# Cross stage of a one-core hybrid decoder kernel: the router's products with its weights held and the tokens moving, the logits turned back one chunk later

## The chip, the core and the metric

The kernel runs on one NeuronCore of a Trainium2 chip. The metric is device time in microseconds (us) of the whole program, the median of several runs. Engines are called as in the profile: PE is TensorE's matmuls and PEld its loads of the held (stationary) operand, DVE is VectorE, ACT is ScalarE, POOL is GpSimd, and SP issues DMAs.

## What is computed

One decoder layer over 2048 tokens of width 1024: a mixer of three parts, a cross attention over 256 memory tokens, and a mixture of 32 experts in 4 groups. The part that the change touches is the router of the mixture, which sees the normalised tokens and gives 4 group logits and 32 expert logits for each of them:

```python
h = h + cross_attend(rmsnorm(h, norm_cross_g[i]), mn, w_cq[i], w_ck[i], w_cv[i], w_co[i])
xn = rmsnorm(h, norm_ffn_g[i]).reshape(b * L, d)          # 2048 x 1024
glog = xn @ w_rg + b_rg                                   # 2048 x 4
elog = (xn @ w_re + b_re).reshape(T, MOE_GROUPS, EXPERTS_PER_GROUP)   # 2048 x 32
```

All of it is float32; the argmax and the top 2 of these logits choose the experts.

## The kernel before

The program is a row of stages, each a block that all engines leave together: the mixer's projections and mixers, the cross stage, the route stage, the experts and the last norm. The tables of the route stage are loaded after the cross stage has been left by every engine.

The cross stage (`cross_and_router`) works on 16 chunks of 128 tokens in a software pipeline of 19 steps. In step i TensorE does, in this order written out by hand: `turn_hn(i-1)`, `out(i)`, `turn_probs(i-2)`, `scores(i-1, 0)`, `turn_cat(i+1)`, `scores(i-1, 1)`, `turn_xn(i-3)`, `cross(i-2, 0)`, `router(i-3)`, `cross(i-2, 1)`. The large products take float16 pairs (`products`, line 110: 24 or 18 matmuls of 128x512 for each half of an output). The four `turn` calls are transposes of 128x1024 float32 (line 1576), which all use the same two PSUM banks, TB; ACT and DVE take the result out of them, and the next turn waits until that is done.

The router (`router`, line 1634) is 8 float32 matmuls for each chunk, one for each 128 rows of the weights. It holds the turned tokens `xnT_c` (128x128) and moves the router weights `w_route` (128x36 of the 4 + 32 columns), and sums in the first 36 columns of `TB[0]`: 128 tokens by 36 logits. A float32 matmul stands in the trace as two passes, each a load and a matmul. DVE (`logits_of`, line 1509) waits for the last of them and adds the bias into `logits`. The next turn of TensorE waits on `logits_taken`, since it writes the same bank. In the last step, 18, only `turn_xn(15)` and `router(15)` are left.

Other places of the program that the prediction reads: line 1614 is the float32 part of the out projection; lines 632, 633, 638 and 643 are small float32 products of the mixers; lines 1219 to 1221 are float32 products 128 wide on both sides; line 1168 is a transpose of 16 rows. Line 638 writes 64 partitions of PSUM, partitions 0 to 63 and 64 to 127 in turn, and the others here write 128.

For every matmul the built program names the part of TensorE's array that it uses, rows by columns. For all of these it is 128x128, but for line 638 (128x64, at column 0 and at column 64 in turn) and line 1168 (32x128).

Of the kernel before, what the change touches and what calls it, by code (L numbers as in the profile page):

```python
# [21 lines left out]
ALU = mybir.AluOpType  # L22
# [3 lines left out]
P = 128  # L26
D = 1024
KT = D // P
T = 2048
NCH = T // P  # L30
# [1220 lines left out]
def cross_and_router(nc, env, dram, score_w, values_t, logits):  # L1251


    with ExitStack() as ctx:
        def sb(name, shape, dt=F32):
            return ctx.enter_context(nc.sbuf_tensor(name, shape, dt))

        sem = nc.alloc_semaphore
        NR = NGR + NE
        wo_s, wo_f = sb("w_out_s", [P, 2, KS, D], F16), sb("w_out_f", [P, KT - KS, D])  # L1260
        wc = sb("w_probs", [P, 2, KT, D], F16)
        wr, br = sb("w_route", [P, KT, NR]), sb("b_route", [P, NR])
# [9 lines left out]
        xnT = sb("xnT_c", [P, KT, P])  # L1272
        heads = [sb("w_co_rows", [P, 2, D])[:, :, :], HH[:, NHR - 2:, :]]
        o_rooms = [X[:, :, :], XN[:, 0:2, :], Pm[:, :, :, :].rearrange("p i h m -> p i (h m)")]
        ss, ms, rs = (sb(n, [P, 2, NCH]) for n in ("ss_c", "ms_c", "rs_c"))
        nm, sm = sb("nm", [P, NCH, CH]), sb("sm", [P, NCH, CH])
        bank = [ctx.enter_context(nc.psum_tensor(f"bankC{i}", [P, 512], F32)) for i in range(8)]
        OB, SB, CB, TB = bank[0:2], bank[2:4], bank[4:6], bank[6:8]
# [6 lines left out]
        o_done, s_done, y_done, r_done = sem("out_products"), sem("scores_done"), sem("cross_products"), sem("router_done")  # L1285
        res1, res2, sq, msd, rsd = sem("out_added"), sem("cross_added"), sem("c_squares"), sem("c_mean"), sem("c_rstd")
        xs, xns, p_max, p_exp, p_ready, lg = sem("x_scaled"), sem("xn_scaled"), sem("scores_max"), sem("scores_exp"), sem("probs_ready"), sem("logits_taken")
        h_st, x_st = [sem(f"h_stored{i}") for i in range(NHR)], [sem(f"xn_stored{i}") for i in range(NXR)]
        dve_c = sem("dve_steps_c")
        ctx.enter_context(nc.allow_non_contiguous_dma(reason="gains by rows, loaded once"))  # L1290
# [161 lines left out]
        def _(dve):  # L1452
# [19 lines left out]
            def add2(c, j):  # L1472
                dve.wait_ge(y_done, 2 * c + j + 1)
                hh = H[c % NHR][:, j * 512:(j + 1) * 512]
                dve.scalar_tensor_tensor(hh, CB[j][:, :], 1.0 / (P_SCALE * V_SCALE), hh, ALU.mult, ALU.add).then_inc(res2, 1)
# [30 lines left out]

            def logits_of(c):
                dve.wait_ge(r_done, c + 1)
                dve.tensor_tensor(logits[:, c, :], TB[0][:, 0:NR], br[:, :], ALU.add).then_inc(lg, 1)

            def probs_weights(h):
                for n in range(4 * h, 4 * h + 4):
# [19 lines left out]
            @steps  # L1532
            def _(i):
                if on(i - 1):
                    rest("hn", i - 1, hnT, N_SCALE)
                if on(i - 3):
                    mean(1, i - 3)
                    scale_xn(i - 3)
                if on(i):
                    add1(i, 0)  # L1540
                    add1(i, 1)
                if on(i - 2):
                    rest("p", i - 2, pT, P_SCALE)
                if on(i):
                    mean(0, i)
                if on(i - 1):
                    top(i - 1, 0)
                if on(i):
                    scale_x(i)
                if on(i + 1):  # L1550
                    rest("cat", i + 1, catT, O_SCALE)
                if on(i - 1):
                    top(i - 1, 1)
                    probs(i - 1)
                if on(i - 2):
                    add2(i - 2, 0)
                if on(i - 3):
                    logits_of(i - 3)
                if on(i - 2):
                    add2(i - 2, 1)  # L1560

        @block.tensor
        def _(pe):
            def turn(kind, c, src):

                n = at[kind, c]
                for j in range(2):
                    if n:
                        pe.wait_ge(t_hi, 2 * n + j - 1)
                        if TURNS[n - 1][0] != "xn":  # L1570
                            pe.wait_ge(t_lo, 2 * rests_until[n] + j - 1)
                        elif j == 0:
                            pe.wait_ge(lg, TURNS[n - 1][1] + 1)
                    for k in range(4):
                        kt = 4 * j + k
                        ins = pe.transpose(TB[j][:, k * P:(k + 1) * P], src[:, kt * P:(kt + 1) * P], ident[:, :])
                    ins.then_inc(turned, 1)

            def turn_cat(c):
                pe.wait_ge(c_ld[c % NCR], c // NCR * 16 + 16)  # L1580
                turn("cat", c, C[c % NCR])

            def turn_hn(c):
                pe.wait_ge(xs, c + 1)
                turn("hn", c, X[:, c % 2, :])

            def turn_probs(c):
                pe.wait_ge(p_ready, c + 1)
                turn("p", c, Pm[:, c % 2, :, :].rearrange("p h m -> p (h m)"))

            def turn_xn(c):
                pe.wait_ge(xns, c + 1)
                turn("xn", c, XN[:, c % NXR, :])

            def taken(kind, c):
                n = at[kind, c]
                pe.wait_ge(t_hi, 2 * n + 2)
                pe.wait_ge(t_lo, 2 * rests_until[n] + 2)

            def parts(t, n, cols=slice(None)):  # L1600
                return [[t[:, h, k, cols] for k in range(n)] for h in range(2)]

            def out(c):
                taken("cat", c)
                if c == 0:
                    pe.wait_ge(wo_lo, KS // 2)
                    pe.wait_ge(f_ld, 16)
                for j in range(2):
                    if c:
                        pe.wait_ge(res1, 2 * c + j - 1)  # L1610
                    jj = slice(j * 512, (j + 1) * 512)
                    products(pe, OB[j][:, :], parts(catT, KS), parts(wo_s, KS, jj), stop=False)
                    for k in range(KT - KS):
                        ins = pe.matmul(OB[j][:, :], s5T[:, k, :], wo_f[:, k, jj], start=False, stop=(k == KT - KS - 1))
                    ins.then_inc(o_done, 1)

            def scores(c, j):
                if j == 0:
                    taken("hn", c)
                if c:  # L1620
                    pe.wait_ge(p_exp, CH * (c - 1) + 2 * j + 2)
                products(pe, SB[j][:, :], parts(hnT, KT), parts(score_w, KT, slice(j * 512, (j + 1) * 512))).then_inc(s_done, 1)

            def cross(c, j):
                if j == 0:
                    taken("p", c)
                if c:
                    pe.wait_ge(res2, 2 * c + j - 1)
                products(pe, CB[j][:, :], parts(pT, KT), parts(wc, KT, slice(j * 512, (j + 1) * 512))).then_inc(y_done, 1)

            def router(c):
                pe.wait_ge(t_hi, 2 * at["xn", c] + 2)
                for kt in range(KT):
                    ins = pe.matmul(TB[0][:, 0:NR], xnT[:, kt, :], wr[:, kt, :], start=(kt == 0), stop=(kt == KT - 1))
                ins.then_inc(r_done, 1)

            def probs_weights(h):
                pe.wait_ge(hd_ld[h % 2], h // 2 * 16 + 16)
                for m in range(MT):
                    for j in range(2):  # L1640
                        n = 4 * h + 2 * m + j
                        if n >= 2:
                            pe.wait_ge(vw_lo, n - 1)
                        for e in range(2):
                            ins = pe.matmul(CB[j][:, :], values_t[:, 2 * h + e, m * P:(m + 1) * P], heads[h % 2][:, e, j * 512:(j + 1) * 512], start=(e == 0), stop=(e == 1))
                        ins.then_inc(vw_done, 1)

            pe.wait_ge(ld, 16)
            probs_weights(0)
            turn_cat(0)  # L1650
            probs_weights(1)
            probs_weights(2)
            probs_weights(3)
            pe.wait_ge(vw_lo, 4 * CH)
            pe.wait_ge(ld, 112)

            @steps
            def _(i):
                if on(i - 1):
                    turn_hn(i - 1)  # L1660
                if on(i):
                    out(i)
                if on(i - 2):
                    turn_probs(i - 2)
                if on(i - 1):
                    scores(i - 1, 0)
                if on(i + 1):
                    turn_cat(i + 1)
                if on(i - 1):
                    scores(i - 1, 1)  # L1670
                if on(i - 3):
                    turn_xn(i - 3)
                if on(i - 2):
                    cross(i - 2, 0)
                if on(i - 3):
                    router(i - 3)
                if on(i - 2):
                    cross(i - 2, 1)

# [707 lines left out]
```

## Time and profile before

| | |
|---|---|
| median of 3 runs | 2793.03 us (2789.65 to 2793.56) |
| profiled execution, its own time | 2793.76 us |
| span of the profiled execution | 2791.8 us |
| busy, whole span: PE / PEld / DVE / ACT / POOL | 86% / 49% / 49% / 33% / 12% |
| the cross stage in the span | about 1190 to 1820.5 us |
| PE busy in the cross stage from 1300 to 1700 us | 100%, at the full clock |

The span reaches from the first to the last instruction; the execution's own time is 1.96 us longer. In a row of the profile such as `PE L1634 MATMUL bankC<-w_route,xnT_c 128*128 128x36 f32 x16`, the tile after the arrow's first name is the moving operand and the second is the held one; 128*128 are the rows that are summed over and the columns held, and 128x36 is the moving operand, 36 columns. A matmul's recorded duration reaches past the start of the next one, so that the pace is read from starts. TensorE has two clocks, 2.4 GHz (granted share 1.00) and 1.2 GHz (0.50).

### The profile page before, as it was taken

What the parts mean: (1) busy time and instruction counts of PE and PEld (TensorE: products, weight loads), DVE (VectorE), ACT (ScalarE), POOL (GpSimd) and SP (SyncE); (2) the same over time, 40 slices, a digit from 0 to 9 for tenths busy, and PEclk for the clock granted to TensorE, in tenths of its full rate; (3) what the DMA queues carried; (4) which work ended last, traced back from release to release, by engine and by line L of the source; (5) the groups of instructions that cost most, each with busy time, mean ns of one, the idle gap of its engine ahead of it and who ended that gap; (6) DMA issues with size and microseconds to landing.
All of it is one profiled execution on the core that took longest, in us unless ns stands there. A gap on an engine that the chain in (4) does not pass through costs nothing. (4 is left out here: it accounts for less than half of the span.)

```text
span 2791.8 us, 35217 instructions
## 1 busy us (share of the span) xinstructions
PE 2395.2 (86%) x12015; PEld 1372.2 (49%) x12016; DVE 1369.8 (49%) x1909; ACT 931.9 (33%) x1354; POOL 332.5 (12%) x277
## 2 busy tenths in 40 slices
PE   1987987987984888689999999827999999999981
PEld 1455456455453777445555555413544444444440
DVE  4425435435334755433333333265755577677733
ACT  4221221221121122322222222114655566666633
POOL 0003013013013000000000000001222121122212
PEclk9987987987986899899999999958999999999995
DMA  7001001000001410421111110037987899999947
GB/s 237 17 23 40 14 23 51 3 23 24 1 8 46 161 46 23 158 87 46 52 55 61 61 53 31 39 128 244 345 250 250 280 318 344 340 340 306 340 124 263
DMA packets 151376, 366.71 MB, mean 131 GB/s; under 512 B 24672, under 2 KB 30176, under 8 KB 151008
## 3 DMA queue, kind: packets, MB, share of 16 engines
q1 hardware_dynamic: 137440, 314.85, 30.9%
q0 software_dynamic: 13824, 50.34, 7.5%
q8 instruction: 74, 1.21, 0.2%
q14 instruction: 38, 0.31, 0.0%
HBM read 303.82 MB, written 61.34 MB: 131 GB/s over the span
## 5 line engine op out<-in xcount | busy, mean ns | idle before, releaser
L110 PE MATMUL bankA<-wi,hnT 128*128 128x512 f16 (+1 forms) x1536 | 292.5, 354 | 0.0
L110 PE MATMUL bankE<-wg,xT 128*128 128x512 f16 x1152 | 262.4, 386 | 25.7 <-DVE xT L2157 21.5
L110 PE MATMUL bankE<-wd,hT 128*128 128x512 f16 x1152 | 256.5, 379 | 1.6 <-DVE hT L2162 1.6
L110 PE MATMUL bankE<-wu,xT 128*128 128x512 f16 x1152 | 257.7, 381 | 0.0
L110 PEld LDWEIGHTS bankA<-wi,hnT 128*128 128x128 f16 x1536 | 150.1, 98 | 142.5
L110 PEld LDWEIGHTS bankE<-wg,xT 128*128 128x128 f16 x1152 | 114.0, 99 | 166.2 <-issue 34.3
L110 PEld LDWEIGHTS bankE<-wd,hT 128*128 128x128 f16 x1152 | 112.6, 98 | 137.6 <-issue 1.9
L110 PEld LDWEIGHTS bankE<-wu,xT 128*128 128x128 f16 x1152 | 113.1, 98 | 126.4 <-issue 1.6
L110 PE MATMUL bankA<-hnT,wi 128*128 128x512 f16 x768 | 168.2, 382 | 7.3 <-DVE hnT L421 7.3
L110 PE MATMUL bankC<-w_probs,probsT 128*128 128x512 f16 x768 | 172.2, 381 | 0.0
L110 PE MATMUL bankC<-score_w,hnT_c 128*128 128x512 f16 x768 | 170.7, 379 | 0.0
L2139 DVE SCALAR_TENSOR_TENSOR wg<-w_rows,wg 128x2048 f16<-128x2048 f32 x64 | 143.8, 2287 | 31.9 <-ACT wg L2024 30.9
L2139 DVE SCALAR_TENSOR_TENSOR wd<-w_rows,wd 128x2048 f16<-128x2048 f32 x64 | 144.3, 2288 | 25.0 <-ACT wd L2024 25.0
L2139 DVE SCALAR_TENSOR_TENSOR wu<-w_rows,wu 128x2048 f16<-128x2048 f32 x64 | 144.3, 2286 | 14.9 <-ACT wu L2024 14.8
L1978 POOL DMA_INDIRECT xr<-scratch_xn_scr,rows_from x48 | 84.7, 1764 | 493.9 <-PE bankE L2208 439.2
L2024 ACT ACTIVATE wg<-w_rows 128x2048 f16<-128x2048 f32 x64 | 119.0, 1904 | 55.2 <-DMA w_rows<-in_w_gate 35.0
L2024 ACT ACTIVATE wd<-w_rows 128x2048 f16<-128x2048 f32 x64 | 119.8, 1905 | 35.7 <-issue 26.1
L110 PE MATMUL bankC<-w_out_s,catT 128*128 128x512 f16 x576 | 129.6, 379 | 1.4 <-DVE w_probs L1516 1.4
L2024 ACT ACTIVATE wu<-w_rows 128x2048 f16<-128x2048 f32 x64 | 119.4, 1898 | 26.8 <-DMA w_rows<-in_w_up 26.8
L110 PEld LDWEIGHTS bankA<-hnT,wi 128*128 128x128 f16 x768 | 75.2, 98 | 99.5 <-DVE hnT L421 8.4
L2162 DVE SCALAR_TENSOR_TENSOR hT<-bankE,hT 128x512 f16<-128x512 f32 x48 | 32.9, 686 | 184.9 <-ACT hT L2055 184.9
L1376 POOL TENSOR_TENSOR rs_c<-ms_c,nhalf_c 128x1 f32<-128x1 f32 x32 | 17.6, 550 | 884.2 <-DVE ms_c L1479 884.2
(400 smaller groups left out, 3459.1 us busy)
## 6 DMA issues: line engine op xcount, KB each, us to landing
w_rows<-in_w_gate SPq DMA_DIRECT2D x64, 1024.0 KB, 7.8
w_rows<-in_w_up SPq DMA_DIRECT2D x64, 1024.0 KB, 11.1
w_rows<-in_w_down SPq DMA_DIRECT2D x64, 1024.0 KB, 11.3
xg<-in_x SPq DMA_DIRECT2D x4, 2048.0 KB, 9.2
cat_t<-scratch_cat SPq DMA_DIRECT2D x16, 512.0 KB, 4.8
Hc<-in_x SPq DMA_DIRECT2D x16, 512.0 KB, 5.2
scratch_ybuf<-Hc SPq DMA_DIRECT2D x16, 512.0 KB, 2.6
scratch_xn_scr<-XNc SPq DMA_DIRECT2D x16, 512.0 KB, 3.0
```

The source lines that it names most:

```text
L110: ins = pe.matmul(o, a[x][k], b[y][k], start=start and k == 0 and j == 0, stop=stop and k == n - 1 and j == 2)
L1376: pool.tensor_tensor(rs[:, k, c:c + 1], ms[:, k, c:c + 1], nhalf[:, 0:1], ALU.pow).then_inc(rsd, 1)
L1978: pool.indirect_dma_start(xr[b % HB][:, :], None, dram["xn_scr"], bass.IndirectOffsetOnAxis(ap=rows_from[:, b:b + 1], axis=0)).then_inc(x_ ...
L2024: act.activation(place(p, slot, 0), room(p), ACT.Copy, scale=W_SCALE).then_inc(done, 1)
L2139: dve.scalar_tensor_tensor(place(p, slot, 1), room(p), W_SCALE, place(p, slot, 0), ALU.mult, ALU.subtract).then_inc(done, 1)
L2162: dve.scalar_tensor_tensor(hT[i][:, 1, :, :], bank[4][:, :].rearrange("p (k n) -> p k n", k=FT), H_SCALE, hT[i][:, 0, :, :], ALU.mult, ALU ...
```

## The change

The router's operands change places: the weights are held (128x36) and the turned tokens move (128x128). The sum is then turned, 36 logits by 128 tokens, in partitions 0 to 35 of `TB[0]`. DVE copies it to a new tile `logits_turned` (two buffers), and TensorE transposes it back to 128 tokens by 36 in columns 128 to 163 of the same bank, right behind the router's products of the next chunk. DVE adds the bias from there. The semaphore `logits_turned_taken` (lgt) is new. At the end one more call of each stands for the last chunk.

```diff
             def logits_of(c):
                 dve.wait_ge(r_done, c + 1)
-                dve.tensor_tensor(logits[:, c, :], TB[0][:, 0:NR], br[:, :], ALU.add).then_inc(lg, 1)
+                if c < NCH:
+                    dve.tensor_copy(lgT[:, c % 2, :], TB[0][0:NR, 0:P]).then_inc(lgt, 1)
+                if c:
+                    dve.tensor_tensor(logits[:, c - 1, :], TB[0][:, P:P + NR], br[:, :], ALU.add).then_inc(lg, 1)
...
                     add2(i - 2, 1)
+            logits_of(NCH)
...
                         elif j == 0:
-                            pe.wait_ge(lg, TURNS[n - 1][1] + 1)
+                            pe.wait_ge(lgt, TURNS[n - 1][1] + 1)
+                            pe.wait_ge(lg, TURNS[n - 1][1])
...
             def router(c):
-                pe.wait_ge(t_hi, 2 * at["xn", c] + 2)
-                for kt in range(KT):
-                    ins = pe.matmul(TB[0][:, 0:NR], xnT[:, kt, :], wr[:, kt, :], start=(kt == 0), stop=(kt == KT - 1))
+                if c < NCH:
+                    pe.wait_ge(t_hi, 2 * at["xn", c] + 2)
+                    for kt in range(KT):
+                        ins = pe.matmul(TB[0][0:NR, 0:P], wr[:, kt, :], xnT[:, kt, :], start=(kt == 0), stop=(kt == KT - 1))
+                if c:
+                    pe.wait_ge(lgt, c)
+                    ins = pe.transpose(TB[0][:, P:P + NR], lgT[:, (c - 1) % 2, :], ident[0:NR, 0:NR])
                 ins.then_inc(r_done, 1)
...
                     cross(i - 2, 1)
+            pe.wait_ge(lg, NCH - 1)
+            router(NCH)
```

In the built program the part of the array named for the router's products goes from 128x128 to 128x64, and the new transpose has 64x128. Everything around them has 128x128.

How the instructions move on TensorE, in the last two steps of the stage (XNc are the normalised tokens, Pm the probabilities, cst_c the identity). Before:

```order
L1576 MATMUL bankC<-cst_c,XNc 128x128 x8
L110 MATMUL bankC<-w_probs,probsT 128x512 x24
L1634 MATMUL bankC<-w_route,xnT_c 128x36 x8
L110 MATMUL bankC<-w_probs,probsT 128x512 x24
L1576 MATMUL bankC<-cst_c,XNc 128x128 x8
L1634 MATMUL bankC<-w_route,xnT_c 128x36 x8
L1254 UNCONDITIONAL_BRANCH
```

And of the change:

```order
L1583 MATMUL bankC<-cst_c,XNc 128x128 x8
L110 MATMUL bankC<-w_probs,probsT 128x512 x24
L1642 MATMUL bankC<-xnT_c,w_route 36x128 x8
L1645 MATMUL bankC<-cst_c,logits_turned 128x36
L110 MATMUL bankC<-w_probs,probsT 128x512 x24
L1583 MATMUL bankC<-cst_c,XNc 128x128 x8
L1642 MATMUL bankC<-xnT_c,w_route 36x128 x8
L1645 MATMUL bankC<-cst_c,logits_turned 128x36 x2
L1254 UNCONDITIONAL_BRANCH
```

The products stay where they were; a transpose stands behind each chunk's products but the first's, and the last chunk has a second one, which turns its own logits.

DVE at the same place (Hc is the residual). Before:

```order
L1475 SCALAR_TENSOR_TENSOR Hc<-bankC,Hc 128x512
L1509 TENSOR_TENSOR logits<-bankC,b_route 128x36
L1475 SCALAR_TENSOR_TENSOR Hc<-bankC,Hc 128x512
L1479 TENSOR_SCALAR ms_c<-ss_c 128x1
L1492 SCALAR_TENSOR_TENSOR XNc<-Hc,rs_c,g_ffn 128x1024
L1509 TENSOR_TENSOR logits<-bankC,b_route 128x36
L1254 UNCONDITIONAL_BRANCH
```

And of the change:

```order
L1477 SCALAR_TENSOR_TENSOR Hc<-bankC,Hc 128x512
L1512 COPY logits_turned<-bankC 36x128
L1514 TENSOR_TENSOR logits<-bankC,b_route 128x36
L1477 SCALAR_TENSOR_TENSOR Hc<-bankC,Hc 128x512
L1481 TENSOR_SCALAR ms_c<-ss_c 128x1
L1494 SCALAR_TENSOR_TENSOR XNc<-Hc,rs_c,g_ffn 128x1024
L1512 COPY logits_turned<-bankC 36x128
L1514 TENSOR_TENSOR logits<-bankC,b_route 128x36 x2
L1254 UNCONDITIONAL_BRANCH
```

Each chunk now has a copy of 36x128 ahead of the add, and at the end two adds follow the last copy, the second of which waits for the last transpose.

## Rows read from the trace of the kernel before

**Rows 1.** Busy time by stretch, cross stage; x counts instructions, then granted clock.
```profile
1300.00:1400.00 100.00, 100.00 (x513) 53.85 (x512) 33.16 (x59) 22.74 (x59) 2.75 (x5) 1.00 0.15 53
...
1700.00:1820.00 120.00, 110.23 (x564) 61.37 (x561) 33.72 (x59) 25.40 (x61) 3.29 (x6) 0.96 0.09 36
```

**Rows 2.** Timeline of PE, within one chunk's period: start, us, engine, line, instructions.
```profile
1583.54 1.88 PE L1614 MATMUL bankC<-w_out_f,s5T 128*128 128x512 f32 x4
1585.25 4.05 PE L110 MATMUL bankC<-w_out_s,catT 128*128 128x512 f16 x18
...
1602.96 1.04 PE L1576 MATMUL bankC<-cst_c,XNc 128*128 128x128 f32 x8
1603.84 5.34 PE L110 MATMUL bankC<-w_probs,probsT 128*128 128x512 f16 x24
```

**Rows 3.** Timeline around one router call, all engines.
```profile
1608.80 0.38 PE L110 MATMUL bankC<-w_probs,probsT 128*128 128x512 f16 x1
1608.80 1.97 PEld L1634 LDWEIGHTS bankC<-w_route,xnT_c 128*128 128x128 f32 x16
1609.01 1.87 PE L1634 MATMUL bankC<-w_route,xnT_c 128*128 128x36 f32 x16
...
1610.72 0.60 PE L110 MATMUL bankC<-w_probs,probsT 128*128 128x512 f16 x2
1610.92 0.20 DVE L1509 TENSOR_TENSOR logits<-bankC,b_route 128x36 f32<-128x36 f32 x1 [1.01 <-PE bankC L1634]
```

**Rows 4.** Timeline of PE, the next chunk's router call.
```profile
1646.14 0.42 PE L1634 MATMUL bankC<-w_route,xnT_c 128*128 128x36 f32 x3
```

**Rows 5.** Timeline of PE in the mixers, passes with 128 columns on both sides.
```profile
1120.16 0.39 PE L1219 MATMUL bankB<-Tm,s_big 128*128 128x128 f32 x2
...
1120.83 0.39 PE L1219 MATMUL bankB<-Tm,s_big 128*128 128x128 f32 x2
```

**Rows 6.** Timelines of PE and PEld around line 638, first and last of 16 places.
```profile
199.17 0.28 PE L633 MATMUL bankA<-S_r,qz 128*128 128x64 f32 x1
...
199.38 0.32 PEld L638 LDWEIGHTS bankA<-vb,qr 128*64 128x64 f32 x8
...
875.57 0.28 PE L633 MATMUL bankA<-S_r,qz 128*128 128x64 f32 x1
...
875.77 0.32 PEld L638 LDWEIGHTS bankA<-vb,qr 128*64 128x64 f32 x8
...
876.00 0.22 PE L638 MATMUL bankA<-vb,qr 128*64 128x64 f32 x1
...
876.15 0.30 PEld L643 LDWEIGHTS bankA<-hnT,E 128*128 128x128 f32 x2
```

**Rows 7.** Timeline of PE and PEld, transpose of 16 rows ahead of full ones, at 1.2 GHz.
```profile
913.33 0.28 PEld L1168 LDWEIGHTS bankB<-cst_b,anat 16*128 16x128 f32 x2 [35.31 <-DMA wglu<-in_s_w_glu]
...
913.65 0.71 PEld L1172 LDWEIGHTS bankB<-cst_b,cnat 128*128 128x128 f32 x4
```

**Rows 8.** Timeline of the end of the stage and the start of the next.
```profile
1813.98 0.32 SPq L1361 DMA_DIRECT2D scratch_xn_scr<-XNc  x1
...
1816.67 3.49 PEld L1634 LDWEIGHTS bankC<-w_route,xnT_c 128*128 128x128 f32 x16 [1.09 <-ACT xnT_c L1387]
...
1820.33 0.20 DVE L1509 TENSOR_TENSOR logits<-bankC,b_route 128x36 f32<-128x36 f32 x1 [6.38 <-PE bankC L1634]
1820.81 0.34 SPq L1732 DMA_DIRECT2D cst_r<-in_cst  x1
...
1823.90 0.22 DVE L1752 TENSOR_REDUCE c<-logits 128x16 f32<-128x64 f32 x1 [2.25 <-DMA cst_r<-in_cst]
```

**Rows 9.** Busy time by stretch, the last router call; the last but two number is the clock.
```profile
1816.60:1820.30 3.70, 3.63 (x16) 3.49 (x16) 0.00 (x0) 0.02 (x1) 0.00 (x0) 0.50 0.00 0
```

**Rows 10.** Groups of DVE in the stage, a read of PSUM 512 wide.
```profile
L1475 DVE SCALAR_TENSOR_TENSOR Hc<-bankC,Hc 128x512 f32<-128x512 f32 x32 | 22.1, 691 | 125.6 <-PE bankC L110 125.6
```

**Rows 11.** Issues of DMA, median us from issue to landing.
```profile
scratch_xn_scr<-XNc SPq DMA_DIRECT2D x16, 512.0 KB, 3.0
```

More of the change, by code:

```diff
@@ L1275, in cross_and_router @@
         ss, ms, rs = (sb(n, [P, 2, NCH]) for n in ("ss_c", "ms_c", "rs_c"))
+        lgT = sb("logits_turned", [NR, 2, P])
         nm, sm = sb("nm", [P, NCH, CH]), sb("sm", [P, NCH, CH])
@@ L1287, in cross_and_router @@
         xs, xns, p_max, p_exp, p_ready, lg = sem("x_scaled"), sem("xn_scaled"), sem("scores_max"), sem("scores_exp"), sem("probs_ready"), sem("logits_taken")
+        lgt = sem("logits_turned_taken")
         h_st, x_st = [sem(f"h_stored{i}") for i in range(NHR)], [sem(f"xn_stored{i}") for i in range(NXR)]
```

## The prediction

> **What bounds the kernel now.** I read the busy time by stretch first, to see which engine fills the cross stage: from 1300 to 1400 us TensorE is busy 100% of the time at the full clock, DVE a third of it, and only in the last 120 us does TensorE lose ten to waits [rows 1]. Next the timeline of TensorE inside one chunk. Its groups stand end to end, with no releaser behind any of them [rows 2], and the router of the next chunk starts at 1646.14, 37.12 us after that of this chunk at 1609.01 [rows 3, 4]. So the stage is TensorE's issue order: what router costs in TensorE time goes onto the end for every chunk, and nothing covers it. The timeline around one router call gives its price: the first pass starts at 1609.01, the next float16 product at 1610.72, which is 1.71 us for 16 passes, 0.107 each [rows 3]. The load of the first one starts at 1608.80, together with the float16 matmul ahead of it, so it is hidden [rows 3]. Last the end of the stage, where the only cover could be the store of the last tokens: it is issued at 1813.98 and such a store lands after 3.0 us, about 1817.0 [rows 8, 11], while DVE's last add ends at 1820.53 and the next stage's table is asked for at 1820.81 [rows 8]. What the end gains or loses is passed on in full, since DVE then waits for that table until 1823.90 [rows 8].
>
> **What one pass is limited by.** A float32 pass streams its moving columns at 0.84 ns each: line 1614 takes 1.71 us (1583.54 to 1585.25) for four passes of 512, 0.428 us each [rows 2]. That makes 0.030 us for 36 columns, 0.054 for 64 and 0.107 for 128. The router streams only 36 and yet takes 0.107, so a load of 128 float32 columns is its bound, and stream and load go on side by side. After the change the held operand has 36 columns (0.03 us if it goes by columns) and the moving one 128: the bound moves from load to stream, of the same 0.107. Where both are 128 wide a pass takes 0.112, from 1120.16 to 1120.83 for the six of three products [rows 5]; eight transposes of one pass each take 0.88 us, 0.110 [rows 2]. I take 0.110: 16 passes are 1.76 us. The swap by itself therefore gains nothing.
>
> **The change of tile.** The products now name a 128x64 part of the array and the new transpose 64x128, between products that name 128x128. The trace has one such sequence at the full clock, line 638. Ahead of it the last pass of line 633 starts at 875.57 and the first load of line 638 at 875.77: 0.20 us, of which its own stream of 64 columns is 0.054, so 0.15 us pass in which nothing is loaded ahead [rows 6]. Behind it the last pass starts at 876.00 and the next load at 876.15: 0.15 less 0.054 is 0.10 us [rows 6]. The first of the 16 places reads alike, 199.17 to 199.38 [rows 6]. A wait for a result would not give one figure in places 676 us apart. At the half clock the transposes of 16 rows also have no load pulled ahead behind them: the next stands at 913.65, after the end of the last small one at 913.61 [rows 7], whereas the router's first load stands 0.21 us ahead of its pass [rows 3]. I take it that a change of tile drains the array and exposes the next load.
>
> **The sum for one chunk**, from the start of the last float16 matmul to that of the next one; before it is 1608.80 to 1610.72, 1.92 us [rows 3]. Now: stream of the float16 matmul 0.21 (1608.80 to 1609.01), drain 0.15, load of 36 columns 0.03, 16 passes 1.76, drain 0.10, the transpose's load 0.08 (128 columns over half the rows: between 0.03 and 0.107), its stream of 36 columns 0.03, drain 0.12 (between the two of line 638), load of the next float16 weights 0.07 (no row shows one that is exposed; between 0.05 and 0.11, half and all of a float32 load). That is 2.55 us, **0.63 us more**. With the lower end of each (drains after the first 0.10, passes 0.109) it is 2.44, +0.52; with the upper (drains 0.15, passes 0.112) 2.73, +0.81. Chunks 1 to 14 pay it: 14 x 0.63 = 8.8 us (7.3 to 11.3). Chunk 0 has no transpose, so it pays 0.63 less 0.23, 0.4 us (0.3 to 0.5).
>
> On DVE each chunk gets a copy ahead of the add. An add of 36 columns takes 0.20 [rows 3] and 512 columns 0.69 [rows 10], so 128 take 0.29; it stands where DVE waits 1.01 us for the router before and then 5 us for the next product [rows 3], so it costs nothing. The transpose of chunk c-1 waits for a copy made a whole chunk, 37 us, earlier. The next turn's two waits are met by the 24 products in between, 5.17 us from 1603.84 to 1609.01 for such a group [rows 2, 3]. No DMA moves.
>
> **The last chunk** has the half clock [rows 9]. Before: from the first load at 1816.67 to DVE at 1820.33 are 3.66 us [rows 8]: sixteen loads of 0.213, a stream of 0.06 and 0.19 until DVE starts. After: load 0.06, sixteen streams 3.41, drain 0.17 (the 0.15 of above, slightly longer at this clock), transpose of chunk 14 0.15 + 0.06, 0.19: 4.04, +0.38. Behind it stands a new round trip that nothing covers: copy 0.29, add of chunk 14 0.20, 0.05 to TensorE, transpose 0.15 + 0.06, 0.19 back: 0.94. Together 1.3 us (1.0 to 1.8).
>
> **Sum**: 8.8 + 0.4 + 1.3 = **+10.5 us** (8.6 to 13.6). The profiled execution took 2793.76 us, so it would take 2804.3; it lies 0.73 above the median shown, and on the median of 2793.03 I forecast **2803.5 us**, 0.38% slower, with 2801.6 to 2806.6 as this case's own range. The route and expert stages only move later.
>
> The Trainium skill's page TensorE: Matmul & The Clock Gate, in What overlaps and what doesn't, says that a weight load overlaps with matmuls in flight only where the row group differs. Router before, all on the full rows, shows 0.107 a pass where load and stream in turn would be 0.137, so here the trace decides against that rule as written; that it might hold for narrow tiles is rival D.
>
> **Rivals.** (A, the forecast: the drains are paid.)
>
> B, **no change: the drains belong to line 638 alone.** It also alternates between two column positions, which the router does not, and a 64-row transpose has no row at the full clock. Then only the passes (16 x 0.0025 = 0.04) and the transpose (0.08) are added, 0.12 a chunk, 14 x 0.12 + 0.04, and 1.1 at the end (0.94 plus 0.2 for the transpose of chunk 14): +2.9, 2795.9 us, 0.10% slower. Against it: the drain stands before line 638 too, ahead of any change of position, and in rows 7. It decides where the three changes of tile cost less than (5.6 - 2.9) / 15 = 0.18 us a chunk together; I have 0.51 for them.
>
> C, **the stream goes at the float16 pace.** 24 products of 512 take 5.17 us, 0.215 each [rows 2, 3], or 0.054 for 128 columns, so that 16 passes would be 0.86 instead of 1.76, 0.9 less. With the drains each chunk is 0.27 faster: 14 x -0.27, -0.5 for chunk 0 and -0.5 at the end: -4.8, 2788.2 us, within 0.2%. With B as well it is -0.78 a chunk, -12.5 in all, 2780.5 us, faster. Against it stands the 0.428 of line 1614 [rows 2]; for it, that no row has a stream of 128 float32 columns over a narrow load. The same page of the Trainium skill, in Back-to-back issue gap, gives 56 ns for 128 columns, which is this rival; line 1614's passes take twice what it would give for 512.
>
> D, **slower still: in a narrow tile load and stream take turns.** Each pass is then 0.03 + 0.107, 0.137 instead of 0.110, 0.43 more a chunk, +6.9 over 16: 2810.4 us. Against it: line 638's eight passes start within 0.23 us, 875.77 to 876.00 [rows 6], 0.058 a pass and position, less than its 64-column load and stream in turn (0.107).
>
> That the change does not do what it says can be left out: its instructions stand in the order as printed.
>
> **How the numbers follow.** 0.2%, 5.6 us, is about what a measurement of this kernel tells from no change. A 0.80, B 0.11, C alone 0.02, C with B 0.02, D 0.05. Slower: A and D, less 0.01 for an A whose drains come out far smaller: 0.84. Within 0.2%: B, C alone and that 0.01: 0.14. Faster: 0.02. The range goes from B to somewhat above A's upper end, since the position of the clock's steps can move the last chunk and the stages behind it by a microsecond or two, as the three runs differ by 3.9 us: 2795.5 to 2809.0; D and C lie outside.
>
> **What would show it.** Each step by a row of the changed profile: router starts 37.75 us apart (A), 37.24 (B), 36.85 (C), 38.2 (D); passes of line 1642 0.11 us apart (half in C, 0.137 in D); a load of line 1642 that starts 0.3 to 0.4 us after the last float16 matmul, not together with it; the next float16 matmul about 0.5 us after the last pass; the first load of the table at 1820.81 + 10.5. The prediction is wrong if the narrow tile's first load stands ahead as before, or if the period grows by less than 0.2 us.

## The result, and the profile after

| | before | changed |
|---|---|---|
| median of 12 runs each | 2790.68 us (2786.76 to 2798.14) | 2799.02 us (2792.73 to 2805.85) |
| ratio of the two | | 1.0027, 95% interval 1.0015 to 1.0038 |
| span of the profiled execution | 2791.8 us | 2798.7 us |
| router calls apart, in the steady part | 37.12 us | 37.57 us |
| first turn of the normalised residual to the load of the next stage's table | 596.9 us (1223.90 to 1820.81) | 604.2 us (1223.97 to 1828.15) |

The change makes the kernel slower, by 0.27% of the time, which is 7.5 us with an interval of 4.2 to 10.6. In the two traces the cross stage is 7.3 us longer. Single runs of one kernel differ by 11 to 13 us, more than the change does, so what follows is read from the period of the calls, which in the steady part repeats within 0.01 us in every trace.

The timeline around one router call of the changed kernel, start and duration in us. It answers to [rows 3]:

```profile
1612.25 0.38 PE L110 MATMUL bankC<-w_probs,probsT 128*128 128x512 f16 x1
1612.55 1.67 PEld L1642 LDWEIGHTS bankC<-xnT_c,w_route 128*36 128x36 f32 x16 [0.42 <-issue]
1612.56 1.94 PE L1642 MATMUL bankC<-xnT_c,w_route 128*36 128x128 f32 x16
...
1614.22 0.27 PE L1642 MATMUL bankC<-xnT_c,w_route 128*36 128x128 f32 x1
1614.42 0.14 PEld L1645 LDWEIGHTS bankC<-cst_c,logits_turned 36*128 36x128 f32 x1 [0.20 <-issue]
1614.42 0.25 PE L1645 MATMUL bankC<-cst_c,logits_turned 36*128 36x36 f32 x1
1614.60 0.33 PEld L110 LDWEIGHTS bankC<-w_probs,probsT 128*128 128x128 f16 x3
1614.61 0.61 PE L110 MATMUL bankC<-w_probs,probsT 128*128 128x512 f16 x2
1614.71 0.28 DVE L1512 COPY logits_turned<-bankC 36x128 f32<-36x128 f32 x1 [1.35 <-PE bankC L1645]
1614.83 0.59 PE L110 MATMUL bankC<-w_probs,probsT 128*128 128x512 f16 x2
```

Before, the first load of the router stood at the start of the last float16 matmul. Now it stands 0.30 us behind that start, and at the same instant as its own pass. The last pass starts at 1614.22 and the transpose's load at 1614.42: 0.20 us, 0.107 of it the pass's own stream. The gaps of the load side are put down to "issue", which is no releaser: nothing that the profile shows was waited for. This document calls such a stretch a drain, the array being left to empty before it is loaded again; the records show that no load starts in it, and the emptying is the reading of that. The float16 load at 1614.60 has no lead over its matmul either. From one float16 matmul to the next across the call it is 1612.25 to 1614.61, 2.36 us, where it was 1.92 [rows 3]. That 0.44 is the whole growth of the period. The next call of the changed kernel starts at 1650.13, 37.57 us later:

```profile
1650.13 0.30 PE L1642 MATMUL bankC<-xnT_c,w_route 128*36 128x128 f32 x1
```

The end of the stage, to be read against [rows 8]:

```profile
1823.26 3.47 PE L1642 MATMUL bankC<-xnT_c,w_route 128*36 128x128 f32 x16 [0.69 <-ACT xnT_c L1389]
...
1826.45 0.27 PE L1642 MATMUL bankC<-xnT_c,w_route 128*36 128x128 f32 x1
1826.65 0.14 PEld L1645 LDWEIGHTS bankC<-cst_c,logits_turned 36*128 36x128 f32 x1 [0.22 <-issue]
...
1826.94 0.28 DVE L1512 COPY logits_turned<-bankC 36x128 f32<-36x128 f32 x1 [6.40 <-PE bankC L1645]
1827.15 0.18 DVE L1514 TENSOR_TENSOR logits<-bankC,b_route 128x36 f32<-128x36 f32 x1
...
1827.39 0.25 PE L1645 MATMUL bankC<-cst_c,logits_turned 36*128 36x36 f32 x1 [0.48 <-DVE logits L1514]
1827.67 0.20 DVE L1514 TENSOR_TENSOR logits<-bankC,b_route 128x36 f32<-128x36 f32 x1 [0.34 <-PE bankC L1645]
1828.15 0.34 SPq L1745 DMA_DIRECT2D cst_r<-in_cst  x1
```

From the first pass to the end of the last add it is 1823.26 to 1827.87, 4.61 us, against 3.86 before (1816.67 to 1820.53, [rows 8]): 0.75 us more. DVE starts 3.68 us after the first pass, about the 3.66 of before, and then the round trip copy, add, transpose, add takes 0.93 where one add of 0.20 stood.

### The profile page after: what moved, and what is told of

Same layout as the page of the kernel before. It is cut to its first block and busy times, and to the rows that moved or that the text cites. A ratio compares the mean times of both kernels' runs of the same rounds, so it can differ in the third digit from the quotient of the medians.

```text
span 2798.7 us, 35281 instructions
## 1 busy us (share of the span) xinstructions
PE 2401.1 (86%) x12031; PEld 1371.1 (49%) x12032; DVE 1375.2 (49%) x1925; ACT 933.0 (33%) x1354; POOL 333.3 (12%) x277
```

## The experiments

Theory T is the forecast's: every change between a narrow and a full tile of the array drains it and exposes the next load, three times in a call. Theory W is the rival explanation for the same 0.45 us: the wait on the copied logits, or 128 float32 columns streamed over a short load, hold up the loads, whatever the tile. In the changed program both come together. The measure is the distance of two router calls in the steady part: 37.12 us before, 37.57 changed. The diffs below are shortened; "..." marks what is left out.

### The same work on a full tile

```diff
-        wr, br = sb("w_route", [P, KT, NR]), sb("b_route", [P, NR])
+        wr, br = sb("w_route", [P, KT, 72]), sb("b_route", [P, NR])
...
-        lgT = sb("logits_turned", [NR, 2, P])
+        lgT = sb("logits_turned", [72, 2, P])
...
+            pool.memset(wr[:, :, NR:], 0.0).then_inc(ld, 1)
...
-                    dve.tensor_copy(lgT[:, c % 2, :], TB[0][0:NR, 0:P]).then_inc(lgt, 1)
+                    dve.tensor_copy(lgT[:, c % 2, :], TB[0][0:72, 0:P]).then_inc(lgt, 1)
...
-                        ins = pe.matmul(TB[0][0:NR, 0:P], wr[:, kt, :], xnT[:, kt, :], start=(kt == 0), stop=(kt == KT - 1))
+                        ins = pe.matmul(TB[0][0:72, 0:P], wr[:, kt, :], xnT[:, kt, :], start=(kt == 0), stop=(kt == KT - 1))
...
-                    ins = pe.transpose(TB[0][:, P:P + NR], lgT[:, (c - 1) % 2, :], ident[0:NR, 0:NR])
+                    ins = pe.transpose(TB[0][:, P:P + 72], lgT[:, (c - 1) % 2, :], ident[0:72, 0:72])
```

> The changed kernel with the held router weights padded with zeros from 36 to 72 columns, and so 72 instead of 36 rows of turned logits: the same waits, passes and order, but products and transpose now name the full 128x128 tile, as everything around them. Theory T (each change of tile drains the array and exposes the next load): no drain is left, 16 passes at 0.109 us and a transpose of about 0.09; the router's calls are 37.26 us apart (before 37.12, changed 37.57), total about 2.5 to 3.5 us over before, most of it the new round trip at the end. Theory W (what is lost comes from the wait on the copied logits or from 128 float32 columns streamed over a short load, not from the tile): still 37.57 or more, about +7 us.

Measured: calls 37.23 us apart. The timeline of PE, and that of PEld, around one call:

```profile
1455.68 0.38 PE L110 MATMUL bankC<-w_probs,probsT 128*128 128x512 f16 x1
1455.89 1.91 PE L1643 MATMUL bankC<-xnT_c,w_route 128*72 128x128 f32 x16
1457.64 0.23 PE L1646 MATMUL bankC<-cst_c,logits_turned 72*128 72x72 f32 x1
1457.71 1.03 PE L110 MATMUL bankC<-w_probs,probsT 128*128 128x512 f16 x4
...
1457.53 0.14 PEld L1646 LDWEIGHTS bankC<-cst_c,logits_turned 72*128 72x128 f32 x1
1457.64 0.81 PEld L110 LDWEIGHTS bankC<-w_probs,probsT 128*128 128x128 f16 x5
```

More columns, the same waits and order, and 0.34 of the 0.45 us are gone. The first pass again stands 0.21 behind the float16 matmul, the load of the transpose 0.11 ahead of its matmul, and no "issue" gap is left. W, which kept both waits and streams, falls as the main cause. Timed, the kernel is at 2794.83 against 2789.71 us, ratio 1.0019 (1.0008 to 1.0029), so it still loses: 5.1 us between the medians, where 2.5 to 3.5 were expected. In the trace the stage takes 3.6 us more than before. Of that 14 x 0.106 + 0.04, 1.5 us, are the calls' own growth, 0.9 is the end with its round trip. The rest, about 1.1 us, lies between the last two calls that have products around them, 21.00 us against 19.76, where the granted clock rises later after a pause: the float16 group there goes from 1793.12 to 1800.44 at a mean granted clock of 0.70, against 1796.40 to 1802.86 at 0.80 before.

### Without turning back

```diff
-                dve.wait_ge(r_done, c + 1)
                 if c < NCH:
+                    dve.wait_ge(r_done, c + 1)
...
                 if c:
                     pe.wait_ge(lgt, c)
-                    ins = pe.transpose(TB[0][:, P:P + NR], lgT[:, (c - 1) % 2, :], ident[0:NR, 0:NR])
-                ins.then_inc(r_done, 1)
+                if c < NCH:
+                    ins.then_inc(r_done, 1)
```

> The changed kernel without the transpose back: the bias is added to what stands in the bank, so the logits are not the reference's. Two changes of tile are left instead of three. Theory T: the first load of the products 0.31 us after the last float16 matmul, and the next float16 load 0.20 us after the last pass; calls 37.39 us apart, as the first pair of the changed kernel shows. Theory W: without the wait and the turned tile in between, loads run ahead again at both ends, calls about 37.15 us apart.

Measured: 37.39 us apart, every one. Timeline of PE and PEld:

```profile
1456.30 0.38 PE L110 MATMUL bankC<-w_probs,probsT 128*128 128x512 f16 x1
1456.61 1.94 PE L1642 MATMUL bankC<-xnT_c,w_route 128*36 128x128 f32 x16
1458.48 0.82 PE L110 MATMUL bankC<-w_probs,probsT 128*128 128x512 f16 x3
...
1458.48 0.55 PEld L110 LDWEIGHTS bankC<-w_probs,probsT 128*128 128x128 f16 x4 [0.20 <-issue]
```

With the products alone, and no transpose behind them, 0.27 us of the loss stays: two changes of tile. The third change and the transpose are the other 0.18. The wait on the copied logits stays in this program, other than its expectation says, so the run speaks of the transpose and not of the wait. The logits are not the reference's here, so the experts are given other tokens, and the total of 2770.86 us (one run) is not to be compared.

### The transpose among the products

```diff
-                    dve.tensor_tensor(logits[:, c - 1, :], TB[0][:, P:P + NR], br[:, :], ALU.add).then_inc(lg, 1)
+                    dve.tensor_tensor(logits[:, c - 1, :], TB[1][:, P:P + NR], br[:, :], ALU.add).then_inc(lg, 1)
...
                     for kt in range(KT):
+                        if c and kt == KT // 2:
+                            pe.wait_ge(lgt, c)
+                            pe.transpose(TB[1][:, P:P + NR], lgT[:, (c - 1) % 2, :], ident[0:NR, 0:NR])
...
-                if c:
+                if c == NCH:
```

> The changed kernel with the transpose moved from behind the 8 products to between the fourth and the fifth, in the other bank of the pair: no work is added, but there are four changes of tile in a call instead of three. Theory T: one more drain of 0.09 and one more exposed load of 0.03 us: calls 37.69 us apart. Theory W, or a cost paid once for each call: 37.57 us as before the move.

Measured: 37.69 us apart. Timeline of PEld:

```profile
1457.81 0.80 PEld L1645 LDWEIGHTS bankC<-xnT_c,w_route 128*36 128x36 f32 x8 [0.42 <-issue]
1458.81 0.14 PEld L1644 LDWEIGHTS bankC<-cst_c,logits_turned 36*128 36x128 f32 x1 [0.20 <-issue]
1458.99 0.80 PEld L1645 LDWEIGHTS bankC<-xnT_c,w_route 128*36 128x36 f32 x8
1459.98 0.33 PEld L110 LDWEIGHTS bankC<-w_probs,probsT 128*128 128x128 f16 x3 [0.20 <-issue]
```

No work was added, only one change of tile (and the transpose writes the other bank of the pair), and the period grew by 0.12 us. The cost goes with the count of changes, not with the call.

### A spare transpose in the kernel before, narrow and full

```diff
                 ins.then_inc(r_done, 1)
+                pe.transpose(TB[1][:, 0:NR], gf[0:NR, 0:P], ident[0:NR, 0:NR])
```

> The kernel before, with one spare transpose of 36 rows (a 64x128 tile) behind each router call, into unused room of the other bank; nothing waits for it. Theory T: two changes of tile. The spare load starts 0.20 us after the router's last pass, the next float16 load 0.18 us behind it; calls 37.41 us apart, 0.29 more than before. Theory W (no waits on copied logits and no 128-column stream here, so nothing to lose): about 37.2 us.

The other has P in place of NR in all four places:

> As the run with the spare transpose of 36 rows, but the spare one has 128 rows and 128 columns, more work in the same 128x128 tile as its neighbours. Theory T: its load is taken ahead, it costs one slot: calls 37.24 us apart, less than with the smaller transpose. If the size of the work decided, it would cost more than the small one, 37.45 or above.

Measured: 37.41 us apart with 36 rows, 37.27 with 128. Timelines of PE of the first, and then of the second:

```profile
1463.34 1.87 PE L1634 MATMUL bankC<-w_route,xnT_c 128*128 128x36 f32 x16
...
1464.93 0.28 PE L1634 MATMUL bankC<-w_route,xnT_c 128*128 128x36 f32 x1
1465.14 0.25 PE L1636 MATMUL bankC<-cst_c,g_ffn 36*128 36x36 f32 x1
1465.32 0.82 PE L110 MATMUL bankC<-w_probs,probsT 128*128 128x512 f16 x3
```

```profile
1456.32 1.87 PE L1634 MATMUL bankC<-w_route,xnT_c 128*128 128x36 f32 x16
1458.02 0.31 PE L1636 MATMUL bankC<-cst_c,g_ffn 128*128 128x128 f32 x1
1458.17 1.03 PE L110 MATMUL bankC<-w_probs,probsT 128*128 128x512 f16 x4
```

In a kernel that has neither the swap nor the wait, a transpose of 36 columns costs 0.29 us and one of 128 costs 0.14. Of what differs between the two, less work and a narrower tile, only the tile speaks for the small one being dearer.

### 64 columns held

> The changed kernel with the held weights padded to 64 instead of 72 columns: 8 columns fewer than in the run on the full tile, but the tile stays 128x64, and 64x128 for the transpose. Theory T: the three drains are back, plus 0.02 us for 28 more columns in the one exposed load and as much for 28 more moving columns of the transpose: calls 37.61 us apart. If it was the odd width of 36 that cost, calls are 37.23 us apart, as with 72 columns.

The edit is that of the first experiment with 64 for 72. Measured: 37.62 us apart, against 37.23 with 72 columns. Eight columns fewer cost 0.39 us more: between 64 and 72 the program's tile goes from 64 to 128 columns, and for the transpose from 64 to 128 rows. The width of 36 is not what costs. The last call of this run, whose end is read further below:

```profile
1818.24 3.67 PE L1643 MATMUL bankC<-xnT_c,w_route 128*64 128x128 f32 x16 [0.69 <-ACT xnT_c L1390]
1822.25 0.28 DVE L1513 COPY logits_turned<-bankC 64x128 f32<-64x128 f32 x1 [6.72 <-PE bankC L1646]
1823.09 0.20 DVE L1515 TENSOR_TENSOR logits<-bankC,b_route 128x36 f32<-128x36 f32 x1 [0.46 <-PE bankC L1646]
```

This run, the one with the transpose among the products and the two with a spare transpose were timed once each: 2794.76, 2798.50, 2798.92 (36 rows) and 2789.60 us (128 rows). The last has more work than the kernel before and yet lies below that kernel's single run beside it, 2792.39, so these totals say nothing that the periods don't.

### Two positions side by side

```diff
-        wr, br = sb("w_route", [P, KT, NR]), sb("b_route", [P, NR])
+        wr, br = sb("w_route", [P, KT, 64]), sb("b_route", [P, NR])
...
-        lgT = sb("logits_turned", [NR, 2, P])
+        lgT, sel = sb("logits_turned", [P, 2, P]), sb("sum_two", [P, NR])
...
+            dve.tensor_tensor(sel[:, :], ident[:, 0:NR], ident[:, 64:64 + NR], ALU.add).then_inc(ld, 1)
...
                     for kt in range(KT):
-                        ins = pe.matmul(TB[0][0:NR, 0:P], wr[:, kt, :], xnT[:, kt, :], start=(kt == 0), stop=(kt == KT - 1))
+                        h = 64 * (kt % 2)
+                        ins = pe.matmul(TB[0][h:h + 64, 0:P], wr[:, kt, :], xnT[:, kt, :], start=(kt < 2), stop=(kt >= KT - 2))
...
-                    ins = pe.transpose(TB[0][:, P:P + NR], lgT[:, (c - 1) % 2, :], ident[0:NR, 0:NR])
+                    ins = pe.matmul(TB[0][:, P:P + NR], lgT[:, (c - 1) % 2, :], sel[:, :], start=True, stop=True)
```

> Held weights padded to 64 columns; even and odd slices of the weights are held at column 0 and column 64 of the array, each summing in its own 64 partitions, and one float32 product with a matrix of ones at two places turns both halves back and adds them. If the two positions stream side by side (line 638 shows two starts within 0.01 us), 16 passes take 8 slots of 0.109: calls 36.8 us apart, 0.3 less than before the change, total about -4 us against before. If they take turns: about 37.7 us apart and +9 us.

Measured: 37.12 became 36.78 us, and the time 2784.38 us against 2789.71 of the kernel before, ratio 0.9984 (0.9975 to 0.9994). Timeline of PE:

```profile
1456.57 0.38 PE L110 MATMUL bankC<-w_probs,probsT 128*128 128x512 f16 x1
1456.88 1.09 PE L1645 MATMUL bankC<-xnT_c,w_route 128*64 128x128 f32 x16
1457.91 0.41 PE L1648 MATMUL bankC<-sum_two,logits_turned 128*128 128x36 f32 x2
1458.15 1.46 PE L110 MATMUL bankC<-w_probs,probsT 128*128 128x512 f16 x6
```

The 16 passes take 1.09 us with the last one's tail, against 1.94 at one position. The two drains are still paid (0.31 ahead, and the sum's load behind), but the halved passes are worth more. Going from one position to the other drains nothing: the last of the 16 passes starts at 1457.70, 0.82 us after the first. At the end of the stage first pass to last add is 3.91 us (1810.10 to 1814.00), about as before the change (3.86): the passes saved there pay for the round trip. This is the one version that beats the kernel before. The Trainium skill's page TensorEngine Tiling (Array Packing), in Performance Considerations, advises the swap for a moving operand of 64 columns or fewer together with column tiling. These two kernels agree: -0.34 us a call with column tiling, +0.45 with the swap alone.

## Why the prediction held, and where its terms were off

**TensorE's issue order bounds the stage: right.** The period grew by what the router's block grew, and nothing covered it. The stage passed its 7.3 us on; the spans of the two profiles differ by 6.9.

**The swap alone gains nothing, since the bound moves from load to stream: right.** The 16 passes stand 0.109 us apart now and stood 0.11 apart before. With a full tile and without drains the call costs 0.11 us more than before: 0.07 for the transpose (1457.64 to 1457.71) and 0.04 for the passes, which take 1.75 us (1455.89 to 1457.64) where they took 1.71.

**A change of tile drains the array: right in kind, its price too high.** The forecast had +0.63 us a call, at least 0.52; measured +0.45. The next float16 matmul was to start about 0.5 us after the last pass and starts 0.39 after it. Terms with what they measured:

| term | forecast | measured |
|---|---|---|
| drain ahead of the products | 0.15 | 0.09 (0.30 less the stream of 0.21) |
| 36-column load and 16 passes | 1.79 | 1.77 |
| drain behind the products | 0.10 | 0.09 (1614.22 to 1614.42, less the stream of 0.107) |
| transpose: load, stream and drain | 0.08 + 0.03 + 0.12 | 0.18 together (1614.42 to 1614.60) |
| float16 load exposed | 0.07 | 0.01 (0.22 to the next float16 matmul, 1614.61 to 1614.83, for the usual 0.215) |

The step that was mis-sized is the drain read ahead of line 638, 0.15 us, which also raised the third drain. The lower end of the forecast's own sum kept this 0.15, so it lies too high as well. The run with the narrow spare transpose suggests why: behind the router's load-bound passes the spare load starts 0.21 us after the recorded start of the last pass (1464.93 to 1465.14), with only 0.03 us of stream in it. That pass is recorded 0.03 us after its own load began:

```profile
1464.90 0.19 PEld L1634 LDWEIGHTS bankC<-w_route,xnT_c 128*128 128x128 f32 x1
```

With a load every 0.11 us, about 0.08 us of the load are still to come at that point. This is an estimate from the spacing; no record marks when the weights are in. It leaves 0.21 - 0.08 - 0.03, 0.10 us, for the drain. Line 633, ahead of line 638, was such a pass too, in the kernel before:

```profile
875.17 0.30 PEld L632 LDWEIGHTS bankA<-vb,hnT 128*128 128x128 f32 x2
875.40 0.30 PEld L633 LDWEIGHTS bankA<-S_r,qz 128*128 128x128 f32 x2
```

From 875.17 to 875.40 there are two loads, so 0.11 us for each, with 0.054 us of stream. Taking the recorded start of the pass as the start of its stream put about 0.05 us of load into the drain. Behind line 638, where load and stream are about equally long, the same reading gave 0.10, and 0.09 was measured at both ends of the changed products. The drain may then be one and the same 0.09 to 0.10 us everywhere at the full clock.

**The exposed float16 load, 0.07, was next to nothing.** Its bounds were set from float32 loads, for want of a row, and 0.01 lies outside their lower end of 0.05. The matmul's recorded start right behind its load does not show this by itself, since a pass can be recorded before its weights are in; that the float16 matmul after it starts 0.22 us later (1614.61 to 1614.83), the usual pace of 0.215 to within 0.01, does.

**The end took 0.75 us for the 1.3 forecast.** The products were to cost 0.38 more there and cost 0.02. Most of that is the clock. The forecast took the whole call at the granted clock of 0.50, as it was before [rows 9]; now the clock rises just ahead of the last pass's start:

```profile
1823.20:1826.30 3.10, 3.04 (x15) 2.62 (x16) 0.00 (x0) 0.01 (x1) 0.00 (x0) 0.50 0.00 0
1826.50:1827.00 0.50, 0.41 (x3) 0.14 (x1) 0.06 (x1) 0.00 (x0) 0.00 (x0) 1.00 0.00 0
```

So the first 15 passes still stand 0.213 us apart, and what follows the last one, from 1826.45 to DVE at 1826.94, takes 0.49 us, as at the full clock (1614.22 to 1614.71) and not the 0.78 forecast. The run with 64 columns held had the granted clock at 0.50 throughout its last call (1818.20 to 1823.30), and there DVE starts 4.01 us after the first pass (1818.24 to 1822.25). Its 28 more columns, once loaded and once streamed, are about 0.09 us of that, an estimate from 0.84 ns a column at the full clock and twice that here; so about 0.24 of the 0.36 is the clock, and 0.12 the forecast's terms. The round trip, from DVE's first start to the start of the last add, took 0.73 (1826.94 to 1827.67) for the 0.94 forecast: the add starts 0.21 us after the copy does, before the copy's recorded end, and the transpose's result is there 0.28 after its start. With 64 columns at the half clock it took 0.84 (1822.25 to 1823.09).

**Sum.** 14 x 0.45 + 0.27 for chunk 0 + 0.75 is 7.3 us, against 10.5 forecast and 8.6 as that case's lower end. The median lies in the stated range, 4.5 us below the forecast, and as a ratio 0.27% for 0.38%. It lies below the 2801.6 at which the forecast's own case ends, and inside the range only because that was drawn down to rival B. Part of the 3.2 us by which the sum was too high, about 0.3, is the clock at the end, and that is luck. DVE's copy cost nothing in the steady part, as forecast, and the two new waits are never waited on there.

**Rivals.** B, drains only at line 638, is excluded by the period (37.24 by it) and by the five experiments that take away, move or add a change of tile elsewhere. C falls by the 0.109 of a pass, and D too, which wanted 0.137. For D the Trainium skill's page TensorE: Matmul & The Clock Gate, in What overlaps and what doesn't, was weighed, which lets a load overlap with matmuls in flight only where the row group differs. The traces differ from it: the narrow passes use all 128 rows each time and still stand 0.109 us apart, less than their load and stream in turn. In these runs it is a change of the tile that ends the overlap.

## What to carry to other kernels

Swapping held and moving operand of this small float32 product traded a bound of the load for a bound of the stream of the same length; it paid only where the freed columns of the array were used at once, as with two positions. A small product between large ones was paid here by the number of changes of tile, about 0.09 us and what is exposed of the next load for each: look for loads that start together with their own matmul, with idle time put down to "issue", and pad to the neighbours' tile where the columns are free. When a gap is read from the starts of matmuls, ask first whether the pass before it was bound by its load.

## What the runs showed that was not expected

- A float32 pass that is bound by its load seems to be recorded before its stream can begin, by an estimated 0.08 us in the router and 0.05 at line 633, so that a gap read behind it looks longer than it is.
- Behind a drain a float16 load of 128 columns delays the products by only 0.01 us.
- The time after a pause at which the granted clock rises moves the same float16 group between 6.46 and 7.32 us from one kernel's trace to another's, 0.86 us, where the change costs one chunk 0.45. A single trace of each can't say how much of that repeats from one execution to the next.
